# Input stage of a transformer block reordered between VectorE and ScalarE, with one more early weight conversion

**Profile.** One profiled execution on the slowest core, in us unless ns is written; L12 is line 12 of the kernel. 1 busy time (PEld: TensorE's weight loads), 2 busy tenths in 40 slices (PEclk: granted clock), 3 DMA queues, 4 the chain that ended last, 5 costly groups with the idle time before them and its releaser, 6 DMA issues.

```text
span 2091.7 us, 32665 instructions; the slowest of 8 cores (2083.0 to 2091.7 us)
## 1 busy us (share of the span) xinstructions
PE 1881.0 (90%) x12854; PEld 1031.8 (49%) x12854; DVE 878.3 (42%) x1345; ACT 438.5 (21%) x690; POOL 267.6 (13%) x512
## 2 busy tenths in 40 slices
PE   5899999889999999999988888888888888898896
PEld 3444444664444444444675545545544544554552
DVE  4711212221443022031454555555565555556655
ACT  5643015882120111100321101101111101110110
POOL 0000011000121100100112121121121111111110
PEclk9999999999999999999999999999999999999998
DMA  9999999999899999999998999999999999999996
GB/s 262 202 118 127 122 128 130 124 112 131 109 134 140 135 139 141 137 218 167 135 134 148 202 209 204 197 208 207 197 209 207 199 203 210 198 211 221 218 215 221
DMA packets 70806, 362.35 MB, mean 173 GB/s; under 512 B 9569, under 2 KB 9825, under 8 KB 56033
## 3 DMA queue, kind: packets, MB, share of 16 engines
q0 software_dynamic: 64176, 324.17, 94.1%
q1 hardware_dynamic: 6482, 36.08, 5.2%
HBM read 607.81 MB, written 76.55 MB: 327 GB/s over the span
## 4 chain that ended last, share of the span: by engine, by line
PE 55%; DMA 38%; issue 3%; DVE 2%; ACT 1%; POOL 1%; DVEq 0%; POOLq 0%; ACTq 0%; SPq 0%
DMA arena<-wx 36%; PE ps L705 11%; PE ps L735 5%; PE ps L541 5%; PE ps L720 5%; PE ps L523 4%; PE ps L835 4%; PE ps L644 3%; PE ps L659 3%; PE ps L579 3%; PE ps L880 2%; PE ps L614 2%; PE ps L594 2%; PE ps L757 1%; PE ps L816 1%
## 5 line engine op out<-in xcount | busy, mean ns | idle before, releaser
L1325 DVE TENSOR_TENSOR arena<-arena,ps 128x1024 f32<-128x1024 f32 x256 | 312.1, 1221 | 212.8 <-PE ps L880 211.8
L835 PE MATMUL ps<-arena 128*128 128x512 bf16 x1024 | 274.5, 394 | 118.0 <-DMA arena<-wx 116.2
L880 PE MATMUL ps<-arena 128*128 128x512 bf16 x1024 | 275.8, 394 | 4.1 <-DVE arena L1325 2.6
L816 PE MATMUL ps<-arena 128*128 128x128 bf16 x4096 | 241.2, 220 | 4.3 <-DVE arena L1307 3.3
L816 PEld LDWEIGHTS ps<-arena 128*128 128x128 bf16 x4096 | 233.0, 98 | 5.0 <-issue 4.8
L835 PEld LDWEIGHTS ps<-arena 128*128 128x128 bf16 x1024 | 99.2, 100 | 261.2 <-issue 161.8
L454 POOL DMA_DIRECT2D arena<-wx x254 | 135.1, 541 | 710.0 <-PE ps L867 374.9
L705 PE MATMUL ps<-arena 128*128 128x512 bf16 x1024 | 222.0, 379 | 0.0
L880 PEld LDWEIGHTS ps<-arena 128*128 128x128 bf16 x1024 | 102.4, 101 | 138.3 <-issue 28.7
L705 PEld LDWEIGHTS ps<-arena 128*128 128x128 bf16 x1024 | 100.1, 98 | 120.1
L1321 DVE CAST arena<-ps 128x1024 bf16<-128x1024 f32 x64 | 78.4, 1225 | 157.4 <-PE ps L816 157.4
(11 more groups left out here) (188 smaller groups left out, 1824.6 us busy)
## 6 DMA issues: line engine op xcount, KB each, us to landing
arena<-wx POOLq DMA_DIRECT2D x254, 512.0 KB, 22.3
wb<-wx POOLq DMA_DIRECT2D x65, 1024.0 KB, 32.0
arena<-wb POOLq DMA_DIRECT2D x65, 1024.0 KB, 26.5
arena<-wd POOLq DMA_DIRECT2D x104, 512.0 KB, 19.5
arena<-xo SPq DMA_DIRECT2D x16, 1024.0 KB, 14.6
arena<-xp SPq DMA_DIRECT2D x8, 1024.0 KB, 13.5
out<-arena SPq DMA_DIRECT2D x8, 1024.0 KB, 6.0
arena<-g2B SPq DMA_DIRECT2D x1, 1024.0 KB, 32.1
```

What stands on the lines that cost most here:

```text
L816: t = e.matmul(psG[:, cc * 128:(cc + 1) * 128], h2[:, j, c_ * 128:(c_ + 1) * 128], Sm[:, j, :], start=(j == 0), stop=(j == 7))
L835: t = e.matmul(ps[:, bank, :], XeT[ex % 2][:, c_, :], w3[:, k, :], start=(c_ == 0), stop=(c_ == 15))
L880: t = e.matmul(ps[:, 2 * hf + nn, :], SgT[x % 8][:, j, :], Yb[x % 4][:, n * 512:(n + 1) * 512], start=(q == 0), stop=(q == 1))
L1325: e.tensor_tensor(out=x1[:, j, hf * 1024:(hf + 1) * 1024], in0=x1[:, j, hf * 1024:(hf + 1) * 1024], in1=psf(2 * hf, 2), op=ALU.add).then_i ...
```

**Timings so far.**

| what | value |
|---|---|
| median of 3 runs | 2094.53 us (2093.16 to 2096.67) |
| profiled execution, its time | 2093.19 us |
| span of the profiled core | 2091.7 us |
| TensorE busy | 1881.0 us (90%) |
| VectorE / ScalarE busy | 878.3 us (42%) / 438.5 us (21%) |
| chain that ended last | PE 55%, DMA 38% (of it `arena<-wx` 36%) |
| first K group starts (L523) | 37.22 us |
| 13th K group starts (L523) | 104.80 us |
| DMA moved, 0 to 20, 20 to 40, 40 to 60 us | 255, 235, 257 GB/s |
| DMA moved, 60 to 75, 75 to 90 us | 209, 243 GB/s |

**Reference program.**

```python
h = rms_norm(x, norm1_g)
z = h @ w_in
u, v = gelu(z[..., OFF_U:OFF_V]), gelu(z[..., OFF_V:OFF_Q])
q, k, va, f_logit = ...            # slices of z; q and k get an rms_norm per head of 128
gates = sigmoid(z[..., OFF_GATE:] + b_gate)
y_sgu = chunked_sgu(u, v, ...) @ w_proj_sgu
y_fox = forgetting_attention(q, k, va, f_logit, q_g, k_g) @ w_proj_fox
x = x + (g_sgu * y_sgu + g_fox * y_fox) @ w_out
h2 = rms_norm(x, norm2_g)
x = x + hierarchical_moe(h2, ...)  # router: 4 groups of 8 experts, top 2; 32 experts of width 512
```

**Modification.** The gain vector g1 is spread over the partitions by four TensorE products; each is now copied out by VectorE as soon as it is there, instead of all by ScalarE after the last. ScalarE copies the second half of the transposes of tiles 0 to 3. VectorE's norm of tile m+5 stands ahead of the K output m-1, and its norm of tile 4 behind the copies of tile 3. ScalarE's statistics run one tile later in the K loop. The last quarter of the first weight block waits for x tile 5 instead of 4, the third for tile 4 instead of 3. The number of converted pieces is 66 (expert 22 gets a third): one copy fewer in the K stage, one more in the U stage, one more in the output product ahead of the router.

```diff
-CONV = [... ((1, 3, 5) if ex == 31 or (ex >= 24 and ex % 2 == 0) else (1, 3))]
+CONV = [... ((1, 3, 5) if ex == 31 or (ex >= 22 and ex % 2 == 0) else (1, 3))]
...
-            2: [(s_qk, 11), (s_qk, 13), (s_qk, 15)],
+            2: [(s_qk, 11), (s_qk, 14)],
...
-            9: [(s_u, 10)],
+            9: [(s_u, 9), (s_u, 12)],
...
-        router_copies = [(s_o, v) for v in (25, 26, 27, 28)]
+        router_copies = [(s_o, v) for v in (25, 26, 27, 28, 29)]
+        def hTd_count(i, half):
+            return i + 1 if i < 4 else 2 * i - 3 + half
...
-                        e.wait_ge(s_xs[(2, 3, 3, 4)[q]], 16)
+                        e.wait_ge(s_xs[(2, 3, 4, 0)[q]], (16, 16, 16, 32)[q])
...
-                    if i:
-                        e.wait_ge(s_hTd, 2 * i - 1 + half)
+                    if i and half and i <= 4:
+                        e.wait_ge(s_hTa, i)
+                    elif i:
+                        e.wait_ge(s_hTd, hTd_count(i - 1, half))
...
             for n in range(4):
-                t = e.matmul(ps[:, n, :], ones_f[0:1, :], g1r[...], start=True, stop=True)
-            t.then_inc(s_g1p, 1)
+                e.matmul(ps[:, n, :], ones_f[0:1, :], g1r[...], start=True, stop=True).then_inc(s_g1p, 1)
...
-                if n >= 4:
+                if n < 4:
+                    e.wait_ge(s_g1c, n + 1)
+                else:
                     e.wait_ge(s_qkd, n - 3)
...
+            def hT_act(i):
+                e.wait_ge(s_tp1, 2 * i + 2)
+                e.activation(out=hTall(i)[:, 8:16, :], in_=ps[:, 7, :]..., func=AF.Copy).then_inc(s_hTa, 1)
...
-            e.wait_ge(s_g1p, 1)
-            for n in range(2):
-                e.activation(out=g1B[:, n * 1024:(n + 1) * 1024], in_=psf(2 * n, 2), func=AF.Copy).then_inc(s_g1c, 1)
             stats(0)
             stats(1)
-            for i in range(4):
-                stats(i + 2)
+            stats(2)
+            hT_act(0)
+            stats(3)
+            hT_act(1)
+            hT_act(2)
+            hT_act(3)
+            stats(4)
             for m in range(32):
                 if m:
                     qk_square(m - 1, (m - 1) % 4)
-                if m < 10:
-                    stats(m + 6)
+                if m < 11:
+                    stats(m + 5)
...
-            e.wait_ge(s_g1c, 2)
+            for n in range(4):
+                e.wait_ge(s_g1p, n + 1)
+                e.tensor_copy(g1B[:, n * 512:(n + 1) * 512], ps[:, n, :]).then_inc(s_g1c, 1)
+            e.wait_ge(s_g1c, 4)
...
-                for half in range(2):
+                for half in range(1 if i < 4 else 2):
...
             for i in range(4):
-                xnorm(i + 1)
+                if i < 3:
+                    xnorm(i + 1)
                 hT_dve(i)
+            xnorm(4)
...
                     hT_dve(m + 4)
+                if m < 11:
+                    xnorm(m + 5)
                 if m:
                     K_out(m - 1)
-                if m < 11:
-                    xnorm(m + 5)
```

More of the change, by code:

```diff
@@ L17 @@
 NEXP = 32
-CONV = [(ex, j) for ex in range(2, 32) for j in ((1, 3, 5) if ex == 31 or (ex >= 24 and ex % 2 == 0) else (1, 3))]
+CONV = [(ex, j) for ex in range(2, 32) for j in ((1, 3, 5) if ex == 31 or (ex >= 22 and ex % 2 == 0) else (1, 3))]
 def build():
@@ L237, in build @@
         s_rt1 = sem("p1_ln")
+        s_hTa = sem("hT_act")
         s_rc1 = sem("p1_rstd")
@@ L506, in tensor_program @@
             for n in range(4):
-                t = e.matmul(ps[:, n, :], ones_f[0:1, :], g1r[:, n * 512:(n + 1) * 512], start=True, stop=True)
-            t.then_inc(s_g1p, 1)
+                e.matmul(ps[:, n, :], ones_f[0:1, :], g1r[:, n * 512:(n + 1) * 512], start=True, stop=True).then_inc(s_g1p, 1)
             for i in range(4):
@@ L518, in tensor_program @@
                 if n < 16 and hh == 0:
-                    e.wait_ge(s_hTd, 8 * tg + 8)
-                if n >= 4:
+                    e.wait_ge(s_hTd, hTd_count(4 * tg + 3, 0 if tg == 0 else 1))
+                    if tg == 0:
+                        e.wait_ge(s_hTa, 4)
+                if n < 4:
+                    e.wait_ge(s_g1c, n + 1)
+                else:
                     e.wait_ge(s_qkd, n - 3)
@@ L899, in scalar_program @@
             e.wait_ge(s_cdve, 1)
+            def hT_act(i):
+                e.wait_ge(s_tp1, 2 * i + 2)
+                e.activation(out=hTall(i)[:, 8:16, :], in_=ps[:, 7, :].bitcast(BF16).rearrange("p (k n) -> p k n", n=128), func=AF.Copy).then_inc(s_hTa, 1)
             def stats(i):
```

**Predicted.** VectorE and x tile supply bind to the 13th K group, TensorE to the router, weight load in the experts. 2094.5 - 10 (input) - 2.5 (expert 22) + 1 (router copy) = 2083 us, range 2077 to 2089.5.

**After the run.** The kernel needs nearly the same time, 0.35% less.

The changed kernel takes 2087.28 us (median of 6, 2084.84 to 2089.04) against 2094.45 us before (median of 6): a ratio of 0.9965, 95% interval 0.9953 to 0.9976, 7.2 us faster. The profiled core has a span of 2086.4 us. In some executions the cores of one die, or two cores of it, show a lower granted clock and take longer, so the times of the experiments further down and the means over the cores of their traces leave out every execution with a core under 0.962 and, in the trace of the whole change run again, the two cores concerned.

What follows compares the result with a forecast made beforehand.

Steps and rivals of the forecast that it cites:

- The start: Input stage: statistics run before the g1 copy, norm starts 4 us earlier, first K group near 31 us instead of 37.2.
- The order in the K loop: K loop on VectorE: norm ahead of K output, round from about 5.2 to 4.6 us, alone saving 6 to 7 us.
- the bound taken from the arrival of the tiles: K loop: x tiles at some 250 GB/s, 16 tiles with two weight blocks needing about 86 us, hold 13th group near 94.5.
- the term of 10 us: Input stage: 13th K group near 94.5 us instead of 104.8, so 10 us saved.
- TensorE carries it unchanged to the experts: From the 13th K group to the experts: the 10 us saved at the input arrives in full.
- costs nothing where TensorE bounds: Copy moved from the K to the U stage: no cost, 0 us.
- Expert 22's third piece: Experts: three converted pieces take 27.5 us, two 31.1; later pairs differ less, so expert 22 gives back about 2.5 us.
- The copy ahead of the router: Ahead of the router: the added copy delays the first expert weights, perhaps by 1 us on the chain.
- strongest way to end slower: First expert's weights late by about 15 us from compressed start and 66th copy, some 2099 us; chance of slower 0.04.

Runs made afterwards that it cites:

- the copy that was issued early: Whole change with its fifth copy ahead of the router issued earlier, with dense block 20, still 66 copies: 2109.7 us against 2108.0 for the kernel before.

**Why the prediction was right, and where it was not.**

The time came out at 2087.28 us, within the range of 2077 to 2089.5 and faster as forecast, but the forecast of 2083 counted 11.5 us of gain where 7.2 were had. The main cause of the measured gain is the input stage: VectorE, not the arrival of the x tiles, held it back. The 13th of the 32 groups of K products starts 11.9 us earlier, at 92.89 us instead of 104.80. The new input stage alone, with the copies that convert weights left as before, took 2101.4 us on another chip against 2108.4 for the kernel before, 7.1 us less (4.4 to 9.4). On the chip of the comparison some 4 us of the earlier start were paid back on the way, and by the traces the 66th converted piece added about nothing.

- The start (said: statistics ahead of the copy of g1, norm at 16.7, first K group near 31). The norm came at 15.44 and the K group at 30.38. With the order in the K loop put back, the start alone brought the 14th K group to 102.5 us, 7.2 ahead of the kernel with only the copies changed, somewhat more than the 6 in the forecast.
- The order in the K loop (said: the K output fills VectorE's idle 0.96 us, a round falls from 5.2 to 4.6, and the x tiles then hold the 13th group at 94.5). A round fell to 4.56 us. The order alone, put on the kernel before, brought the 14th group to 102.3 us, from 107.4 before. The 13th group came at 92.89, so the bound taken from the arrival of the tiles was a little too strict, and the term of 10 us was 11 to 12.
- The step that failed: "TensorE carries it unchanged to the experts". It did so through K, V and Q (11.2 us at the start of attention, mean of the cores). Then attention gave back 2.5 us, 119.3 against 116.8. This stage is not TensorE's own: of its length some 7 to 14 us per core are stalls without a releaser, and in 303 of 320 of them a packet of 16384 bytes on the transfer queue named `instruction` lands 0.9 to 1.8 us before TensorE goes on: it waits for its instructions while the transfers are full. Moving one copy from the K to the U stage, of which the forecast said that it "costs nothing where TensorE bounds", lengthens attention: 119.5 us with the new input stage and only this copy moved, 115.7 with the copies as before. But in the latter the V branch behind it waited for its weights, and attention with the two stages behind it took nearly as long: 236.8 us against 237.3, where the kernel before took 234.3 and the one with only the norm moved first 234.0. So part of what was lost there may go with the earlier input itself; how much is not settled.
- Expert 22's third piece (said: 2.5 us back). Experts 22 and 23 together took 60.1 instead of 62.5 us: 2.4.
- The copy ahead of the router (said: perhaps 1 us). On the chip of the comparison expert 1 came 1.5 us later after expert 0 than before. What decides here is how far ahead of the experts the last copy lands, and this was not looked for. On this chip the kernel before had room: its transfers were nearly idle (share 0.16, mean of the cores) from 10 to 20 us after the first expert product, and the last copy landed 21.6 us ahead of that product. The added copy used the room up: share 1.03, lead 9.5 us. On the other chips there was no such room even with four copies ahead of the router: share 0.96 and lead 10.3 us with the new input stage alone. There a fifth copy costs: with the new input stage and this copy alone, expert 1 came after 32.0 us, against 23.0 and 24.2 in two kernels with four. In all nine traces from the other chips, expert 1 comes after 23.0 to 24.4 us where the last copy lands 8 to 11 us ahead of the first expert product, and after 30.6 to 33.6 where it lands less than 2 us ahead or behind. The earlier input is not the reason: with the same copies on the same chip, a start 7.2 us earlier left the lead at 1.4 us against 1.7.
- Experts 1 to 21 took 1.9 us more in all than before on the chip of the comparison (623.0 against 621.1 over 20 experts). On the other chips kernels with 65 and with 66 pieces overlap here (629.2 to 630.9 and 629.4 to 632.4), so this is within the spread of executions.

So the range held, and in part by luck. By the traces the 66th piece came out at about nothing on the chip of the comparison; it was not measured alone there. On others it used up the gain: the whole change took 2109.8 us against 2108.0 for the kernel before (median of four against 16, from 0.4 us faster to 7.0 slower), where the input stage alone gained 7.1 us, and the copies alone were slower, ratio 1.0050 (1.0031 to 1.0068). The forecast named late first weights as its strongest way to end slower. It put the cost at 15 us; the measured delay of expert 1 is 8. What failed in pricing it is that the transfers were taken as full throughout: they had one gap ahead of expert 1, into which the copy fitted on the chip of the comparison, and which on the other chips was not there.

The Trainium skill, DMA: Bandwidth & Descriptors, section "Issuing engines are not separate DMA queues", states that transfers of all issuing engines run on the same 16 DMA engines and interleave. No run here tests that between engines: the copy that was issued early and the weights of the output product that it held up, by a wait of 8.3 us on one core, were both issued by GpSimd. The same page, section "Queues, rings and completion order", states of the queues that SyncE and ScalarE issue on that each DMA engine takes a ring's descriptors in order. GpSimd's copies behave alike here: issued 3.5 to 8.9 us apart, they landed 9.2 and 9.1 us apart, and with one copy more ahead of the expert weights, on another chip, expert 1 came 8 us later.

**What to carry to other kernels.**

Before moving a background transfer, find where the queue runs dry, and count from there: work fits free of charge only into that gap. Do not count on all of it: the gap of 10 us here was there on one chip and gone on the others. Past the gap, a transfer comes out again as a wait of whatever is loaded next behind it, be it weights or the engine's own instructions. Place the loads that a bound stage starts with ahead of the background work, or end the background work a transfer's length before them. And a gain in an early stage should be followed stage by stage over all cores: the cores of one execution differ by up to 18 us in attention (105.1 to 122.7 us), more than the whole change is worth.

**What the runs showed of the hardware.**

- The kernel before took 2094.45 us on one chip and 2108.4, 2108.0 and 2107.96 us beside the runs on others, 0.7% more. The stages bound by TensorE agree to 0.1 us (V 116.2 in all traces). The transfers do not: an expert takes 31.1 us on the first and 31.5 on the others, and with the whole change the fifth copy from the end lands 32 us after its issue on the first (1000.3 to 1032.6) and 44 on another (1003.2 to 1047.0). A schedule that has expert 1 after 23.6 us on one chip has it after 33.6 on another.
- Attention took 105 to 129 us on single cores of the same stage, with stalls of up to 6 us without a releaser in the profile. In 303 of 320 of them a packet of 16384 bytes on the queue named `instruction` lands 0.9 to 1.8 us before TensorE goes on. In the kernel before 25 of the 27 stalls over 1.2 us without a releaser stand in attention, the stage of many small products, with the transfers full there (share about 1.0).
- TensorE's granted clock was at half for 11.5 to 21.3 us of attention in the mean of the cores (1.2 instead of 2.4 GHz), in stretches that begin 0.5 to 5.3 us after such a stall or another gap over 1.2 us begins.
